# Waiting by halves for turned tiles, a stacked bias product, and two more homes for bias tiles

### Which function is being tuned?

```python
# second block, layer 0: indexer-selected latent attention and banded attention
q_a, c_kv, q_i, k_i, w_i, q_b, k_b, v_b = split_cols(x @ w_in, EVEN_WIDTHS)
bias = tbl[rel_bucket(dist)]            # one 256 x 256 bias tile for each head
lg = einsum('bqhc,bqkc->bqhk', ql_b, c_sel) * HEAD_DIM ** -0.5 + bias
...
# second block, layer 1: 15 compressed keys for each of 2 key groups
kc = compress_blocks(k_cmp, pe_k, w1_k, w2_k)
dist_c = pos[:, None] - cmp_end[None, :]          # 256 x 15
bias_c = tbl[rel_bucket(dist_c)]                  # 256 x 15 x 16 heads
lg = einsum('bsghd,bngd->bghsn', qg, kc) * scale + bias_c
...
# every layer: projections and the feed-forward start from a normed h
h = layer_norm(ALPHA * h + mix, ln_g, ln_b)
y = (silu(h @ w_gate) * (h @ w_up)) @ w_down
```

### What does the change do?

1. After a norm the first product of a tile waits for the copy of chunks 0 to 3 of `hT` before its step k = 0, and for the copy of chunks 4 to 7 before k = 4.
2. The 30 bias products become 4. `bucket_up` holds four copies of the one-hot rows on 128 partitions, each turned by 16 more columns, and the table stands block-diagonal in `table_up`, zeros elsewhere, so one product gives four keys (64 columns). Only the 15 columns of the second tile are made; the first tile takes its seven visible keys from the same columns, shifted by eight.
3. The turns of `compress_in` go through ring `s` in place of ring `a`.
4. The 16 bias tiles of the even attention rotate through six buffers: the four of before and two in `proj`, free once the last turn of the latent queries has been copied. GpSimd waits for whatever tile last lived in the same buffer.

```diff
-        "c_bucket_up": onehot[:, ::-1].copy(),
+        "c_bucket_up": np.concatenate([np.roll(onehot[:, ::-1], 16 * r, axis=1) for r in range(4)]).astype(f),
...
+            around = [(even[0] + n) % BIAS_SLOTS for n in range(BIAS_SLOTS)] + [BIAS_SLOTS, BIAS_SLOTS + 1] if even else []
+            home = around[(m - even[0]) % len(around)] if m in even else m % BIAS_SLOTS
+            bias_home.append(home)
+            bias_after.append(lodger.get(home))
+            lodger[home] = m
...
+            return proj[:, home - BIAS_SLOTS, 0:T * S].rearrange("p (t s) -> p t s", t=T)
...
+                        pool.memset(table_up, 0.0).then_inc(*lane.tick(pool_order))
+                        pool.wait_ge(*lane.own())
+                        tables_up = [(table_up[32 * r:32 * r + 32, 16 * r:16 * r + 16], a["rel_table_2"])
+                                     for r in range(4)]
...
-                        if m >= BIAS_SLOTS:
-                            pool.wait_ge(*lane.of(("bias_used", m - BIAS_SLOTS)))
+                        if bias_after[m] is not None:
+                            pool.wait_ge(*lane.of(("bias_used", bias_after[m])))
+                        elif bias_home[m] >= BIAS_SLOTS:
+                            pool.wait_ge(*lane.of(("latent_turned", 1)))
...
                     for k in range(s["k"]):
+                        if fresh and k in (0, 4):
+                            pe.wait_ge(*lane.of(("hT", stage_n, t, k)))
                         last = pe.matmul(b[:, 0:c], lhs[:, k, t * P:(t + 1) * P], v[:, k, :],
...
-                    pe.wait_ge(*lane.of(("hT", stage_n, t)))
-                    for f0, w, v, r, b, n in parts:
+                    for m, (f0, w, v, r, b, n) in enumerate(parts):
...
                             for k in range(KD):
+                                if m == 0 and f == 0 and k in (0, 4):
+                                    pe.wait_ge(*lane.of(("hT", stage_n, t, k)))
...
-                small_turn([proj[:, t, c:c + P] for c in (1024, 1152) for t in range(T)], P)
+                small_turn([proj[:, t, c:c + P] for c in (1024, 1152) for t in range(T)], P, "s")
...
-                for t in range(T):
-                    for i in range(CMP):
-                        o = 16 * (CMP * t + i)
-                        at = 256 + P * t - 16 * i - 31
-                        last = pe.matmul(b[:, o:o + 16], bucket_up[:, at:at + P], table_up, start=True, stop=True)
+                for i in range(0, CMP, 4):
+                    at = 256 + P - 16 * i - 31
+                    last = pe.matmul(b[:, 16 * i:16 * i + 64], bucket_up[:, at:at + P], table_up, start=True, stop=True)
...
-                    act.wait_ge(*lane.of(("full", "a", m)))
+                    act.wait_ge(*lane.of(("full", "s", m)))
...
-                for t in range(T):
-                    got = b[:, 240 * t:240 * t + 240].rearrange("p (n m q) -> p q m n", n=CMP, m=2)
+                got = b[:, 0:240].rearrange("p (n m q) -> p q m n", n=CMP, m=2)
+                for t, (n0, count) in enumerate(((8, 7), (0, CMP))):
...
+                    if count < CMP:
+                        post(dve.tensor_copy(bias[:, :, :, count:CMP], late[:, :, :, count:CMP]))
+                    post(dve.tensor_tensor(bias[:, :, :, 0:count], got[:, :, :, n0:n0 + count], late[:, :, :, 0:count],
+                                           ALU.add), ("free", "d", n), sem=d_free)
```

More of the change, by code:

```diff
@@ L510, in build @@
         slot_landed = [sem(f"slot_landed{n}") for n in range(SLOTS)]
-        bias_landed = [sem(f"bias_landed{n}") for n in range(BIAS_SLOTS)]
+        bias_landed = [sem(f"bias_landed{n}") for n in range(BIAS_SLOTS + T)]
         vec_landed = [sem(f"vec_landed{n}") for n in range(VEC_SLOTS)]
@@ L591, in build @@
         pairs = small[0:8 * CMP, 176:184]
-        table_up, bucket_up = small[0:32, 192:208], NF[0:32, 1536:2048]
+        table_up, bucket_up = small[:, 304:368], NF[:, 1536:2048]
         cmp_bias = PT[:, 1].rearrange("p a k n -> p (a k n)")[:, 0:2 * 240]
@@ L612, in build, with bias_tile @@
         flats = {"N": NF, "hT": hT[:, :, :].rearrange("p k s -> p (k s)"), "mid": mid[:, :], "DOf": DOf}
+        even = sorted({j["bias"] for _, s in stages for u in s.get("units", []) for j in u["jobs"]
+                       if any(x.get("selected") for v in s["units"] for x in v["jobs"])})
+        bias_home, bias_after, lodger = [], [], {}
+        for m in range(len(biases)):
+            around = [(even[0] + n) % BIAS_SLOTS for n in range(BIAS_SLOTS)] + [BIAS_SLOTS, BIAS_SLOTS + 1] if even else []
[3 more added lines that the diff above has]
+            lodger[home] = m
+        def bias_tile(m):
+            home = bias_home[m]
+            if home < BIAS_SLOTS:
+                return bias_t[:, home]
+            return proj[:, home - BIAS_SLOTS, 0:T * S].rearrange("p (t s) -> p t s", t=T)
         turned_at = {(0, 0): 0, (0, 1): 1, (1, 1): 2, (1, 0): 3}
@@ L818, in _ @@
                                 "(j a) d -> j (a d)", a=2)).then_inc(*lane.tick(pe_landed, ("pe",), by=16))
-                        for dst, src in ((ended, a["c_ended"].rearrange("(t p) n -> p t n", p=P)),
-                                         (table_up, a["rel_table_2"]), (bucket_up, a["c_bucket_up"]),
-                                         (pairs, a["c_pair"][0:8 * CMP])):
+                        pool.memset(table_up, 0.0).then_inc(*lane.tick(pool_order))
+                        pool.wait_ge(*lane.own())
+                        tables_up = [(table_up[32 * r:32 * r + 32, 16 * r:16 * r + 16], a["rel_table_2"])
+                                     for r in range(4)]
+                        for dst, src in ((ended, a["c_ended"].rearrange("(t p) n -> p t n", p=P)), *tables_up,
+                                         (bucket_up, a["c_bucket_up"]), (pairs, a["c_pair"][0:8 * CMP])):
                             pool.dma_start(dst, src).then_inc(*lane.tick(gain_landed, ("ended",), by=16))
@@ L828, in _ @@
                         kind, *where = biases[m]
-                        landed = bias_landed[m % BIAS_SLOTS]
-                        tile = bias_t[:, m % BIAS_SLOTS]
-                        if m >= BIAS_SLOTS:
-                            pool.wait_ge(*lane.of(("bias_used", m - BIAS_SLOTS)))
+                        landed = bias_landed[bias_home[m]]
+                        tile = bias_tile(m)
+                        if bias_after[m] is not None:
+                            pool.wait_ge(*lane.of(("bias_used", bias_after[m])))
+                        elif bias_home[m] >= BIAS_SLOTS:
+                            pool.wait_ge(*lane.of(("latent_turned", 1)))
                         if kind == "na":
@@ L892, in linear, with product @@
                 lhs = named[s["lhs"]]
-                def product(block_of, t):
+                def product(block_of, t, fresh=False):
                     w, _, c = block_of
@@ L906, in linear @@
                     turn_tile(s, t)
-                    pe.wait_ge(*lane.of(("hT", stage_n, t)))
-                    for block_of in s["blocks"][:lead]:
-                        product(block_of, t)
+                    for m, block_of in enumerate(s["blocks"][:lead]):
+                        product(block_of, t, fresh=m == 0)
                 for block_of in s["blocks"][lead:]:
@@ L1137, in ffn, with small_turn @@
                     down(*late[1], accs, False, True, [t], t == T - 1)
-            def small_turn(parts, width):
-                b, n = bank(lane, "a")
-                pe.wait_ge(*emptied(lane, "a", n))
+            def small_turn(parts, width, r="a"):
+                b, n = bank(lane, r)
+                pe.wait_ge(*emptied(lane, r, n))
                 for m, piece in enumerate(parts):
                     last = pe.transpose(b[0:width, m * P:(m + 1) * P], piece, ident[:, :])
-                last.then_inc(*lane.tick(a_full, ("full", "a", n)))
+                last.then_inc(*lane.tick(filled[r], ("full", r, n)))
             def index_scores(s, stage_n):
@@ L1197, in compress_in @@
                     pe.wait_ge(*lane.of(("lin", s["src"], 0, t)))
-                small_turn([proj[:, t, c:c + P] for c in (1024, 1152) for t in range(T)], P)
+                small_turn([proj[:, t, c:c + P] for c in (1024, 1152) for t in range(T)], P, "s")
                 pe.wait_ge(*lane.of(("pe",)))
-                b, n = bank(lane, "a")
-                pe.wait_ge(*emptied(lane, "a", n))
-                pe.transpose(b[:, 0:32], PEN, ident[0:32, 0:32]).then_inc(*lane.tick(a_full, ("full", "a", n)))
+                b, n = bank(lane, "s")
+                pe.wait_ge(*emptied(lane, "s", n))
+                pe.transpose(b[:, 0:32], PEN, ident[0:32, 0:32]).then_inc(*lane.tick(s_full, ("full", "s", n)))
             def compress_hidden(s):
@@ L1543, in turn_tile @@
                     act.activation(hT[:, k0:k0 + 4, t * P:(t + 1) * P], b[:, :].rearrange("p (k s) -> p k s", k=4),
```

(28 more changed lines are left out.)

### What did one profiled run look like?

One profiled execution on the slowest core, in us unless ns is written; L12 is line 12 of the kernel. 1 busy time (PEld: TensorE's weight loads), 2 busy tenths in 40 slices (PEclk: granted clock), 3 DMA queues, 4 the chain that ended last, 5 costly groups with the idle time before them and its releaser, 6 DMA issues.

```text
span 2528.9 us, 33457 instructions
## 1 busy us (share of the span) xinstructions
PE 2430.2 (96%) x14725; PEld 1310.8 (52%) x14725; DVE 482.4 (19%) x1208; ACT 399.0 (16%) x967; POOL 108.8 (4%) x186
## 2 busy tenths in 40 slices
PE   7999999999999989999999998999999999999997
PEld 3578675487776454776756754333333333333332
DVE  3241002232001441200021523011101110101012
ACT  1330000151000141200011621111101111110111
POOL 3210100000000020100000200000000000000000
PEclk9899999979999999999997998999999999999999
DMA  9547723614434263344424233999999999999994
GB/s 293 194 44 155 273 91 130 220 47 168 142 132 146 94 226 117 108 153 139 146 83 168 76 141 135 369 390 371 357 368 392 336 377 383 379 349 369 391 372 158
DMA packets 244388, 567.89 MB, mean 225 GB/s; under 512 B 10224, under 2 KB 21680, under 8 KB 244240
## 3 DMA queue, kind: packets, MB, share of 16 engines
q1 hardware_dynamic: 232352, 532.24, 57.5%
q0 software_dynamic: 11888, 33.46, 6.1%
HBM read 556.49 MB, written 9.18 MB: 224 GB/s over the span
## 4 chain that ended last, share of the span: by engine, by line
PE 93%; ACT 3%; DVE 2%; issue 1%; DMA 0%; DVEq 0%; POOL 0%; SPq 0%; ACTq 0%
PE ps_d L1300 15%; PE ps_a L900 13%; PE ps_x L1327 8%; PE ps_s L1300 8%; PE ps_a L1092 7%; PE ps_d L1092 7%; PE ps_x L1109 4%; PE ps_s L1109 4%; PE ps_x L1333 4%; PE ps_x L1007 3%; PE ps_s L942 3%; PE ps_x L942 3%; PE ps_a L1076 2%; PE ps_a L989 2%; PE ps_d L1076 2%; PE ps_s L1284 1%
## 5 line engine op out<-in xcount | busy, mean ns | idle before, releaser
L900 PE MATMUL ps_a<-slots,hT 128*128 128x512 f32 (+4 forms) x672 | 282.7, 579 | 17.6 <-ACT hT L1543 9.8
L1327 PE MATMUL ps_x<-slots,PT 128*32 128x512 f32 x1792 | 212.9, 592 | 0.8 <-ACT PT L1714 0.8
L900 PEld LDWEIGHTS ps_a<-slots,hT 128*128 128x128 f32 x672 | 129.0, 199 | 162.9 <-issue 148.0
L1300 PE MATMUL ps_d<-slots,hT 128*32 128x512 f32 x1792 | 195.8, 593 | 0.6 <-ACT hT L1664 0.6
L1300 PE MATMUL ps_d<-slots,N 128*32 128x512 f32 x1792 | 196.0, 593 | 0.0
L1092 PE MATMUL ps_a<-hT,slots 128*128 128x256 f32 x864 | 192.7, 381 | 3.1 <-issue 3.1
L1092 PE MATMUL ps_d<-hT,slots 128*128 128x256 f32 x864 | 190.9, 379 | 0.0
L1092 PEld LDWEIGHTS ps_a<-hT,slots 128*128 128x128 f32 x864 | 165.0, 191 | 31.2 <-issue 9.1
L1092 PEld LDWEIGHTS ps_d<-hT,slots 128*128 128x128 f32 x864 | 164.2, 190 | 22.3
L2407 DVE TENSOR_TENSOR proj<-proj,ps_d 128x512 f32<-128x512 f32 x33 | 22.7, 688 | 598.3 <-PE ps_d L1092 524.3
L1327 PEld LDWEIGHTS ps_x<-slots,PT 128*32 128x32 f32 x1792 | 58.1, 110 | 133.0 <-issue 133.0
(11 more groups left out here) (349 smaller groups left out, 2310.1 us busy)
## 6 DMA issues: line engine op xcount, KB each, us to landing
slots<-in_moe_w_gate SPq DMA_DIRECT2D x56, 2048.0 KB, 9.5
slots<-in_moe_w_up SPq DMA_DIRECT2D x56, 2048.0 KB, 10.9
slots<-in_moe_w_down SPq DMA_DIRECT2D x56, 2048.0 KB, 11.3
slots<-in_ffn_w_gate_up SPq DMA_DIRECT2D x20, 2048.0 KB, 9.9
slots<-in_ffn_w_down SPq DMA_DIRECT2D x10, 2048.0 KB, 8.5
slots<-in_w_in SPq DMA_DIRECT2D x8, 2048.0 KB, 8.6
slots<-in_ff_w_gate SPq DMA_DIRECT2D x5, 2048.0 KB, 8.1
slots<-in_ff_w_up SPq DMA_DIRECT2D x5, 2048.0 KB, 7.8
```

The lines of the kernel that those rows point to most:

```text
L900: last = pe.matmul(b[:, 0:c], lhs[:, k, t * P:(t + 1) * P], v[:, k, :], start=(k == 0), stop=(k == s["k"] - 1))
L1300: last = pe.matmul(b[TILE * j:TILE * j + TILE, :], x_of[i][:, k, TILE * c:TILE * c + TILE], views[w][:, k, :], start=(k == 0), stop=(k == ...
L1327: last = pe.matmul(b0[TILE * j:TILE * j + TILE, :], mine(f + o, c), v[:, f + o, 512 * half:512 * half + 512], start=(first and o == 0), st ...
```

### What were the times without the change?

| | before |
|---|---|
| median of 3 runs | 2506.47 us |
| profiled execution, its own time | 2530.67 us |
| its span in the profile | 2528.9 us |
| mean granted TensorE clock | 0.973 of full |
| PE busy | 2430.2 us (96%) |
| PE weight load busy | 1310.8 us (52%) |
| DVE busy | 482.4 us (19%) |
| ACT busy | 399.0 us (16%) |
| POOL busy | 108.8 us (4%) |
| chain that ended last | PE 93%, ACT 3%, DVE 2%, issue 1%, DMA 0% |

### What was expected?

The prediction took TensorE to bound the kernel wherever the change acts. Its terms, 10 + 11 + 5 + 3.5, gave about 29.5 us off the median of 2506.47 us, so 2477 us, expected within 2466 to 2489 us.

### Faster or slower?

New time over old: 0.9876, so faster.

The kernel takes 2480.88 us (median of 16 runs, 2470.48 to 2501.07) against 2516.09 us for the kernel before in its 16 runs (2502.96 to 2523.37). The ratio is 0.9876, 95% interval 0.9854 to 0.9898: 1.2% faster, about 31 us (the means are 30.6 us apart, the medians 35.2 us).

A forecast was written before the change was run, and what follows sets the result against it.

The forecast's parts named there:

- TensorE's queue is the path to the end: Wherever the change acts: TensorE, 96% busy and 93% of the chain of waits, bounds the kernel; shortening its queue shortens the end.
- The way to the other side: Experts: weights pace them and take back 29.5 us; three more clock drops, ending near 2520 us; slower by over 0.5%: 0.02.
- Waiting for the first half of `hT` only: Products after a norm: 19 waits for the copies into hT each get 0.5 us shorter, about 10 us less.
- Four stacked products: Bias products of the compressed keys: 12.98 us of 60 passes become 8 passes of about 1.8 us, about 11 us less.
- The turns in another ring: Projection behind the compressed turns: its 2.85 us bank wait goes and lost clock may return, 3 to 6 us, taken as 5.
- Six homes: Even attention: VectorE's 5.08 us wait for a bias tile goes, 2 us of wait come back, about 3.5 us less.

### Why was the prediction right?

The prediction was 2477 us with a range of 2466 to 2489 us, 29.5 us less than before; measured were 2480.88 us and a ratio of 0.9876, interval 0.9854 to 0.9898, about 31 us less. The main cause of the gain is the position bias of the compressed keys made by four stacked products in place of 30 small ones. With the 30 put back into the kernel after, it took 2492.8 us against 2480.9 us, 11.9 us of the 31. The runs scatter too much for that figure alone (the ratios to the kernel before, 0.9907 and 0.9876, have overlapping intervals), but the stretch of TensorE's work around the bias products took 37.7 to 39.3 us in the profiles of three kernels with 30 products and 25.3 to 28.5 us in those of five with four, 11.4 us less on average. Half waits give 8 us, the two further homes 2 to 4.5 us, the other PSUM ring 3 to 6 us.

Luck has a share in how close the number came. The forecast was set against a median of 3 runs, 2506.47 us; over 16 runs the kernel before takes 2516.09 us, 9.6 us more. And the four parts, each put back alone into the kernel after, cost 11.9 us (30 products), 3.9 us (whole waits), 4.2 us (turns in the old ring) and 1.2 us (four homes) in the median, 21 us together and not 31. With the time lost to half clock taken off each run, they cost 4.9, 8.0, 3.1 and 1.8 us, together 17.8 of the 18.6 us that before and after are then apart, so the work and the waits are accounted for. The clock is not: the runs after lose 13.4 us less to it than those before, of which the 30 products put back brought 4.2 us and no other part more than 0.5 us. The other 9 us come from no part of the change that the runs could name.

- That TensorE's queue is the path to the end, so that what leaves it arrives in full: right. TensorE starts the experts 43.1 us earlier in the profile after and the kernel ends 43.1 us earlier; the experts themselves take 928.8 us from their first product to the last of that kind in both. The way to the other side, that the weights pace the experts and take the gain back, did not happen.
- Waiting for the first half of `hT` only, forecast at 10 us (19 waits of 0.5 us, which are 9.5): right in mechanism, 8.1 us in size. The waits went from 14.3 to 6.2 us, because each got 0.43 us shorter and not 0.5. ScalarE's two copies take 1.08 us together, so the first one is done 0.48 us before the second.
- Four stacked products, forecast at 11 us: right in size. The products themselves went from 12.98 to 1.74 us (1.8 was forecast), and another 1.4 us came from the projection behind, which had spent its first 6 us at half clock before and spends 3 us there now; the 30-column products ahead took 1.7 us more, so 10.9 us are left between the two profiles. The forecast did not see that this term hangs on the clock: the 30 products had run at half clock. With the time lost to half clock taken off, the kernel after with the 30 products is only 4.9 us slower, and the kernel before with the four is 8.5 us faster, than without.
- The turns in another ring, forecast at 5 us, of which 2.85 us wait and about 2 us clock: this is the term whose ground was weak. The forecast took the fall of the clock (6.8 us at half clock around the pause) as half the work of the pause. With the pause put back alone the next projection was issued in 13.97 us at full clock, with the pause gone 14.00 us, while the two kernels in which the fall came took 16.9 us. Only the 2.9 us wait is sure. Between the two profiles of before and after the whole 5.7 us did appear, so the sum did not suffer; that the fall was in the profile before was chance as far as these profiles show.
- Six homes, forecast at 3.5 us (5 us of wait gone, 2 us back one unit later): right in mechanism. VectorE's wait went from 5.08 us at the third unit to 2.30 us at the fourth. The attention got 4.5 us shorter from profile to profile and 1.9 us longer when the four homes were put back alone, because the half clock then lay in the wait and not behind it. So 3.5 us is inside what was seen, but not confirmed.
- What was not in the sum: the profile before, at 2530.67 us, was longer than any of the 16 runs. It held a fall of the clock in the first block's second attention that cost 12.9 us and was absent in the profile after. The forecast set its sum against the median and not against that profile, and so stayed clear of it. In the two profiles the four places give 8.1 + 10.9 + 5.7 + 4.5 = 29.2 us and this fall 12.9 us, together 42.1 of the 43.1 us.

Open is whether the change also moves the odds of the falls in the first block. Around the compressed keys the two profiles differ by 10.2 us of time lost to half clock (34 us at half clock between 1300 and 1380 us before, 13.6 us there after, half of the difference), but the profile after has the least of the five kernels built on it there, and the runs tie only 4.2 us to the 30 products. The rest fits the falls in the two attention stages of the first block. They came in six of six places (two in each profile) in the three kernels built on the one before and in two of ten in the five built on the one after, at about 13 us each, yet nothing in the runs ties them to one part of the change, and one profile of each kernel is little to count by.

### What carries over to other kernels?

Many products of few columns in a row are dear where TensorE is the bottleneck. At half clock a pass of 16 columns took 0.216 us here and a pass of 64 columns 0.218 us, so four of the small products stacked along the rows, with a block-diagonal operand, cost no more than one; and the clock was already at half when they ran. Look for that before anything finer. A wait for the last of several pieces can be split at the piece where the consumer really needs the next one; 0.43 us each in 19 waits was 8 us here. When the parts of a change are worth 2 to 12 us and the clock scatters the runs by 30 us, take the time lost to half clock (the span times one minus the mean granted clock) off each run's time, and compare the same stretch in the traces, rather than medians of four runs.

### What did the runs show of the hardware that was not expected?

- The granted clock fell to 1.2 GHz while the profile shows no gap of TensorE: in the kernel before it fell to half within a run of 64 passes of 128x30, back to back (0.82 in the window 1320 to 1330 us, PE busy 10.00 of 10.00 us), and in the first block's attention it stayed near 0.5 for three windows of 10 us with PE busy in all of them. The same attention ran at 1.00 in the profile after, also busy without a gap.
- A pause of 2.85 us at the same place was followed by a fall in two profiles (the next projection took 16.87 and 16.85 us) and by none in a third (13.97 us).
- One such fall in the first block costs about 13 us, 0.5% of the kernel. Four runs of the kernel before with only the four stacked products, whose gain was 12.5 us in the trace, showed 3.4 us in the median.
